# Loading the weight stream of a decoder layer in pairs of units

### Which function is being tuned?

```python
proj = x @ w_in
y_nsa = nsa_attention(proj[...], ...) @ w_branch_nsa
y_mla = mla_attention(proj[...], ...) @ w_branch_mla
x = layer_norm(ALPHA * x + (mg0 * y_nsa + mg1 * y_mla) @ w_mix_out, ...)
x = layer_norm(ALPHA * x + memory_attention(x, mem, mem_w_q, mem_w_k, mem_w_v, mem_w_o), ...)
# PEER: 8 heads, top 16 of 128^2 experts each, by product keys
act = gelu(einsum('chkd,cd->chk', expert_u[e_c], x_c))
out = einsum('chk,chkd->cd', g_c * act, expert_v[e_c])
x = layer_norm(ALPHA * x + out, ...)
```

### What was edited?

The planner now walks in steps of one or two units. Where two neighbouring slots of the same tensor (`PAIRED`) are free together, or nearly (the second at most two units of `freed` later), both go to two neighbouring units, and both carry the later of the two `FREE_AFTER`. Units 0, 1 and the last one stay single, and no pair crosses a unit at which a place opens or closes. `WIDTH` holds each issue's width. SyncE issues one DMA for a pair, into the two slots as one row of 16 KB per partition, on the first slot's semaphore; `landings` gives PE the semaphore and count for either unit. The host lays the pair out in HBM with both rows of a partition behind each other. To make neighbours, `ring_own` and `ring_heads` become one tensor `ring_out`, and `ring_flat` goes behind it in the numbering. The gathers stay single.

```diff
--- before.py
+++ after.py
@@ -127,8 +127,9 @@
 
 
 
-SLOT_X, SLOT_MEM, SLOT_FLAT, SLOT_OWN, SLOT_HEADS, SLOT_MID = (
+SLOT_X, SLOT_MEM, SLOT_OWN, SLOT_HEADS, SLOT_FLAT, SLOT_MID = (
     (RING, RING + 1), (RING + 2, RING + 3), (RING + 4,), (RING + 5,), (RING + 6,), (RING + 7,))
+PAIRED = [(k, k + 1) for k in range(0, RING + 6, 2)]
 SLOTS = RING + 8
 MEM_FROM = UNIT_AT["b1", 0]
 CLOSED = [(0, SLOT_X, LAST["ckv"]), (0, SLOT_FLAT, LAST["w1v"]), (0, SLOT_OWN, LAST["nb3"]), (0, SLOT_HEADS, LAST["mb3"]),
@@ -138,8 +139,10 @@
 def slots_of_units():
 
     freed = {k: k - SLOTS for k in range(SLOTS)}
-    slots, before = [], []
-    for u in range(WEIGHT_UNITS + len(GATHERED)):
+    slots, before, width = [], [], {}
+    events = {start for start, _, _ in CLOSED}
+    u = 0
+    while u < WEIGHT_UNITS + len(GATHERED):
         for start, group, until in CLOSED:
             for k in group if u == start else ():
                 if until is None:
@@ -147,13 +150,31 @@
                 else:
                     freed[k] = until
         slot = min(freed, key=freed.get)
-        slots.append(slot)
-        before.append(freed[slot])
-        freed[slot] = u
-    return slots, before
-
-
-SLOT, FREE_AFTER = slots_of_units()
+        taken = (slot,)
+        for pair in PAIRED if 2 <= u < WEIGHT_UNITS - 1 and u + 1 not in events else ():
+            if slot in pair and all(k in freed and freed[k] <= max(freed[slot] + 2, -1) for k in pair):
+                taken = pair
+        width[u] = len(taken)
+        for k in taken:
+            slots.append(k)
+            before.append(max(freed[j] for j in taken))
+        for k in taken:
+            freed[k] = u
+            u += 1
+    return slots, before, width
+
+
+SLOT, FREE_AFTER, WIDTH = slots_of_units()
+
+
+def issue_of(unit):
+    return unit if unit in WIDTH else unit - 1
+
+
+def landings(unit):
+
+    first = issue_of(unit)
+    return SLOT[first], sum(SLOT[u] == SLOT[first] for u in WIDTH if u <= first)
 
 
 def bucket_rows(core):
@@ -238,17 +259,20 @@
             + [("x2_nat", [P, 512], F32), ("res3", [P, 512], F32), ("key_s", [P, 2, N_KEYS], F32),
                ("cand", [P, TOPK, TOPK], F32), ("pick", [P, 2, TOPK, TOPK], F32), ("x2_rep", [P, D], F32)])
 
+        (x_own, q_t, qn_t, o_nsa, o_mla, merge_nsa, bias), (ring_out,) = overlay(
+            "out", 2 * UNIT, [(n, [P, KD, TOK], F32) for n in ("x_own", "q_t", "qn_t", "o_nsa")]
+            + [("o_mla", [P, HEADS, TOK], F32), ("merge_nsa", [P, KD, TOK], F32), ("bias", [P, STEPS, T], F32)],
+            [("ring_out", [P, 2, UNIT], F32)])
         (flat,), (ring_flat,), (mem_k, mem_v) = overlay(
             "cmp", UNIT, [("flat", [P, 2, CMP_BLOCK, 2 * CMP_PAD], F32)], [("ring_flat", [P, UNIT], F32)],
             [("mem_k", [P, MEM_HEADS, T], F32), ("mem_v", [P, TT, 512], F32)])
 
-        (x_own, q_t, qn_t, o_nsa), (ring_own,) = overlay(
-            "own", UNIT, [(n, [P, KD, TOK], F32) for n in ("x_own", "q_t", "qn_t", "o_nsa")], [("ring_own", [P, UNIT], F32)])
-        (o_mla, merge_nsa, bias), (ring_heads,) = overlay(
-            "heads", UNIT, [("o_mla", [P, HEADS, TOK], F32), ("merge_nsa", [P, KD, TOK], F32), ("bias", [P, STEPS, T], F32)],
-            [("ring_heads", [P, UNIT], F32)])
-        slots = [ring[:, k, :] for k in range(RING)] + [r[:, k, :] for r in (ring_x, ring_mem) for k in range(2)]
-        slots += [ring_flat[:, :], ring_own[:, :], ring_heads[:, :], ring_mid[:, :]]
+        wide = {}
+        for rows, base in ((ring, 0), (ring_x, SLOT_X[0]), (ring_mem, SLOT_MEM[0]), (ring_out, SLOT_OWN[0])):
+            for k in range(0, rows.shape[1], 2):
+                wide[base + k] = rows[:, k:k + 2, :].rearrange("p k c -> p (k c)")
+        slots = [ring[:, k, :] for k in range(RING)] + [r[:, k, :] for r in (ring_x, ring_mem, ring_out) for k in range(2)]
+        slots += [ring_flat[:, :], ring_mid[:, :]]
         x_alpha = sb("x_alpha", [P, KD, TOK])
         merge_mla = sb("merge_mla", [P, KD, TOK])
         ahead = sb("ahead", [P, T])
@@ -437,8 +461,12 @@
 
                     sp.wait_ge(used, max(n for n in range(u) if SLOT[n] in SLOT_MEM) + 1)
                     sp.dma_start(mem_t[:, :, :], a["mem_t"]).then_inc(mem_in, 16)
-                wait_slot_free(sp, u)
-                sp.dma_start(place(u), a["stream"][u, :, :]).then_inc(unit_in[SLOT[u]], 16)
+                if u in WIDTH:
+                    wait_slot_free(sp, u)
+                if u not in WIDTH:
+                    continue
+                rows = a["stream"][u * P * UNIT:(u + WIDTH[u]) * P * UNIT].rearrange("(p c) -> p c", p=P)
+                sp.dma_start(wide[SLOT[u]] if WIDTH[u] == 2 else place(u), rows).then_inc(unit_in[SLOT[u]], 16)
                 if u == 0:
                     for dst, src in const_loads:
                         sp.dma_start(dst, src).then_inc(const_in, 16)
@@ -451,7 +479,8 @@
             def landed(name, m=0):
 
                 unit = UNIT_AT[name, m]
-                pe.wait_ge(unit_in[SLOT[unit]], 16 * (SLOT[:unit].count(SLOT[unit]) + 1))
+                slot, count = landings(unit)
+                pe.wait_ge(unit_in[slot], 16 * count)
                 return place(unit)
 
             def wait_empty(b, stage):
@@ -1352,7 +1381,11 @@
     uv = i["mla_w_uv"][0].reshape(4, P, STEPS, 512).transpose(2, 1, 0, 3).reshape(STEPS, 1, P, UNIT)
     for s in range(STEPS):
         parts[f"uk{s}"], parts[f"uv{s}"] = uk[s], uv[s]
-    return np.stack([parts[n][m] for n, m in STREAM])
+    units = np.stack([parts[n][m] for n, m in STREAM])
+    for u in WIDTH:
+        if u < WEIGHT_UNITS and WIDTH[u] == 2:
+            units[u:u + 2] = units[u:u + 2].transpose(1, 0, 2).reshape(2, P, UNIT)
+    return units.reshape(-1)
 
 
 def shared_arrays(i):
```

### What does the profiler show before the change?

The page is one execution under the profiler, slowest core; times in us unless marked ns, Lnnn a source line. Parts: engine busy times, 40 slices in busy tenths (PEclk is TensorE's granted clock), DMA queues, the critical chain, the costliest instruction groups (busy, mean ns, idle before and its releaser), DMA issues.

```text
span 807.5 us, 7416 instructions; the slowest of 8 cores (805.5 to 807.5 us)
## 1 busy us (share of the span) xinstructions
PE 538.3 (67%) x3160; PEld 237.3 (29%) x3160; DVE 201.4 (25%) x471; ACT 57.0 (7%) x138; POOL 97.3 (12%) x80
## 2 busy tenths in 40 slices
PE   2999999789787775779878566695835042405134
PEld 2866753333342221247322101132422010000000
DVE  0101000220231110100100100145547954170531
ACT  0000000210321010000000000011202000000000
POOL 1000000001000000000000000000041687283000
PEclk9999999899997966779959555598867575555555
DMA  8999999999999999999999999999999999999993
GB/s 267 340 332 321 341 344 345 331 338 339 346 343 330 340 342 344 328 345 344 341 336 337 342 343 347 334 340 341 342 334 330 342 344 342 329 343 338 341 334 118
DMA packets 38160, 267.65 MB, mean 331 GB/s; under 512 B 4950, under 2 KB 5435, under 8 KB 6000
## 3 DMA queue, kind: packets, MB, share of 16 engines
q1 hardware_dynamic: 27936, 199.16, 72.6%
q0 software_dynamic: 9616, 67.85, 24.8%
q10 hardware_dynamic: 576, 0.18, 0.1%
HBM read 266.88 MB, written 0.28 MB: 331 GB/s over the span
## 4 chain that ended last, share of the span: by engine, by line
DMA 57%; PE 33%; DVE 6%; ACT 1%; issue 1%; SPq 0%; POOL 0%; POOLq 0%; DVEq 0%; ACTq 0%
DMA t_ring<-stream 33%; DMA t_ring<-peer_v,t_experts 16%; PE big L534 10%; PE big L547 9%; DMA t_ring_x<-stream 8%; PE acc L499 6%; PE big L836 2%; PE big L672 2%; DVE t_ring L1261 1%; PE acc L521 1%; PE fold L488 1%; DVE t_ring_x L1261 1%; DVE t_partial L993 0%; PE big L595 0%; DVE t_row_sums L1051 0%
## 5 line engine op out<-in xcount | busy, mean ns | idle before, releaser
L836 PE MATMUL big<-t_ring,t_diag 128*32 128x512 f32 x160 | 33.9, 948 | 114.1 <-DVE t_diag L1269 100.0
L1311 POOL DMA_INDIRECT t_ring<-peer_u,t_experts x20 | 31.6, 1578 | 424.4 <-PE acc L499 398.4
L499 PE MATMUL acc<-t_ring,t_x_own 128*32 128x512 f32 x432 | 64.4, 685 | 19.8 <-DMA t_ring<-stream 19.6
L993 DVE STREAM_TRANSPOSE t_partial<-acc 128x512 f32<-128x512 f32 (+1 forms) x37 | 25.9, 700 | 199.0 <-PE acc L499 178.4
L1261 DVE CUSTOM_DVE_ANT_0 t_ring<-t_ring,t_x_rep 128x2048 f32<-128x2048 f32 x20 | 45.7, 2292 | 64.2 <-DMA t_ring<-peer_u,t_experts 58.4
L534 PE MATMUL big<-t_x_all,t_ring 128*128 128x256 f32 x224 | 52.6, 395 | 0.0
L534 PEld LDWEIGHTS big<-t_x_all,t_ring 128*128 128x128 f32 x224 | 43.7, 198 | 9.8 <-issue 3.7
L836 PEld LDWEIGHTS big<-t_ring,t_diag 128*32 128x32 f32 x160 | 4.3, 132 | 141.5 <-DVE t_diag L1269 78.6
L547 PE MATMUL big<-t_ring,t_x_all 128*128 128x512 f32 x96 | 42.8, 599 | 0.0
L499 PE MATMUL acc<-t_ring,t_y_sum 128*32 128x512 f32 x88 | 20.4, 1018 | 11.9 <-DMA t_ring<-stream 11.0
L499 PE MATMUL acc<-t_ring,t_o_mla 128*32 128x512 f32 x104 | 19.7, 855 | 12.1 <-DMA t_ring<-stream 12.1
(11 more groups left out here) (295 smaller groups left out, 595.2 us busy)
## 6 DMA issues: line engine op xcount, KB each, us to landing
t_ring<-stream SPq DMA_DIRECT2D x139, 1024.0 KB, 32.7
t_ring_x<-stream SPq DMA_DIRECT2D x18, 1024.0 KB, 32.9
t_ring_mem<-stream SPq DMA_DIRECT2D x14, 1024.0 KB, 32.3
t_ring_mid<-stream SPq DMA_DIRECT2D x4, 1024.0 KB, 30.0
t_ring_flat<-stream SPq DMA_DIRECT2D x4, 1024.0 KB, 32.2
t_ring_own<-stream SPq DMA_DIRECT2D x4, 1024.0 KB
t_x_all<-x_all SPq DMA_DIRECT2D x1, 2048.0 KB, 11.2
t_mem_t<-mem_t SPq DMA_DIRECT2D x1, 2048.0 KB, 31.6
```

The lines of the kernel that those rows point to most:

```text
L499: mm = pe.matmul(acc[lit(name) % 2][j * TOK:(j + 1) * TOK, :], tokens[:, GRP * m + j, :], w[:, j * 512:(j + 1) * 512], start=m == 0, stop= ...
L836: mm = pe.matmul(big[1][q * TOK:(q + 1) * TOK, :], diag[:, pair % 2, j, :], rows[:, q * 512:(q + 1) * 512], start=pair + j == 0, stop=pair ...
L993: dve.transpose(partial[:, n % 2, 0:cols], acc[n % 2][:, 0:cols]).then_inc(acc_taken[n % 2], 1)
L1311: pool.indirect_dma_start(place(unit), None, a["peer_" + table], bass.IndirectOffsetOnAxis(ap=experts[:, pair, j:j + 1], axis=0)).then_inc ...
```

### How long did it take before?

| | us |
|---|---|
| three runs | 810.49, 811.29, 812.55 (median 811.29) |
| profiled execution, time | 809.87 |
| its span, core 7 (the slowest) | 807.5 |
| the other cores' spans | 805.5 to 807.4 |
| busy: PE, VectorE, GpSimd, ScalarE | 538.3, 201.4, 97.3, 57.0 |

### What happened to the run time?

The edit saved 0.53% of the run time.

| | us |
|---|---|
| changed kernel, median of 4 runs | 806.80 (806.66 to 809.06) |
| kernel before, median of 4 runs | 811.83 (810.49 to 812.55) |
| ratio | 0.9947, 95% interval 0.9935 to 0.9959 |
| profiled execution after, its span | 806.66, 804.9 (cores 802.9 to 804.9) |

The change makes the kernel 0.53% faster, 4.3 us of 811.8 (3.3 to 5.3 by the interval; the ratio goes by the means, 811.7 and 807.3, and the two medians lie 5.0 us apart). Between the two profiled executions it is 809.87 - 806.66 = 3.2 us.

What follows compares the result with a forecast made beforehand. DMA transfer was taken to bound nearly the whole 807.5 us span. Profiled 809.87 us with terms 0 + 0 - 0.8 gave 809.1, or 810.5 on the scale of the runs' median, 1.4 higher; range 804 to 816.

Steps and rivals of the forecast that it cites:

- The bound: Whole kernel: DMA transfer at a mean 331 GB/s fills the span of 807.5 us; PE is no second bound.
- Parts 1 and 2: Stream issues: 83 merged issues save 0 us; pairs waiting for both slots cost 0 us, queue at worst 16.5 us.
- The last stage: 598 to 613 us: the stream gets more rate beside the gathers, `pq3` starts a little earlier, the end unmoved.
- Part 3: Stream rows of 16 KB: 11,952 packets fewer, data packets' overhead regained as waiting, only 1,328 tiny packets save, 0.8 us.
- Rival A: Stream packets: the engine's time per packet counts in full, 5.2 to 7.8 us less, 803.5 to 806.1; chance 0.27.
- Rival B: Stream's long rows travel more slowly, as cores collide more in memory; 8.7 us more, 820.0; chance 0.17.
- Rival C: DMA queue runs dry because PE, late by a pair, frees slots too late; tens of us; chance 0.04.
- Rival D: Stream transfers: each has a fixed time that shows, 83 fewer estimated at 166 us; chance about 0.
- T: Follow-up runs' rival: something is saved for each transfer (issue, completion), so merging alone keeps 0.994 to 0.996; no chance given.
- The sign named for a wrong mechanism: Whole kernel: the prediction is wrong if the mean rate moves by over 0.3% either way.
- The finer sign: Stream queue q1 near 47 us per MB; 46.5 or less speaks for Rival A, 47.6 or more for Rival B.

Runs made afterwards that it cites:

- e5: The kernel before, unedited, measured against itself on a second chip; ratio 1.0002 (0.9972 to 1.0033).
- e11: e4 repeated on a third chip; 1.0003 (0.9987 to 1.0019) of the kernel before.
- e4: The changed kernel's slots and waits, but each pair sent as two DMAs in 8 KB rows; 1.0065 (1.0027 to 1.0102) of the kernel before.
- e7: The changed kernel with a 256-byte HBM gap between the halves of each long row, making 8 KB packets; 0.998 (0.9939 to 1.0021) of the kernel before.
- e8: The kernel before with each stream unit in 4 KB rows, same transfers; 1.0152 (1.0108 to 1.0196) of the kernel before, 12.3 us slower.
- e6: The changed kernel, unedited, measured again on a second chip; 0.9931 (0.9906 to 0.9957) of the kernel before.
- e9: The changed kernel with 25 groups of four units as 4 MB DMAs in 32 KB rows; 1.003 (1.0013 to 1.0047) of the kernel before.
- e12: The kernel before with each unit sent as two DMAs of 64 partitions, rows of 8 KB; 975 us in one run.

### Why the prediction came out as it did

**The bound: right, with a gap.** DMA digits of 9 and the same end of the chain. But I told the reader that PE's third of the chain must not be read as a second bound. That holds at a granted clock of 0.96 in 80 to 240 us; at 0.84 the same program loses 5% of its DMA share there and ends 8 us later (e5). PE is the next bound, by a small margin., at a clock of 1.00, couldn't show it.

**Parts 1 and 2: right.** Issues and waits were to cost nothing: 22.0 us of queue at the least, against a feared 16.5, and e11 at 1.0003 (e4, on another chip, at 1.0065, stays unexplained). The last stage shifted as foretold, by 9.4 us, and without effect: PE's last matmuls of `pq3` start at 603.51 us

```profile
603.51 1.22 PE L528 MATMUL acc<-t_ring,t_x_t 128*32 128x512 f32 x8 [2.10 <-DMA t_ring<-stream]
```

(612.93 before), and in 598 to 613 us the stream has 2.0% left to do, against 13.3%:

```profile
q0 software_dynamic: 658, 4.81, 96.1%
q1 hardware_dynamic: 16, 0.11, 2.0%
```

**Part 3: wrong term, right packets.** The packet count was exact. The step that failed is "a data packet's overhead is regained as waiting. Only the 1,328 tiny packets carry no bytes", with its 0.8 us. It is the other way round: the tiny packets show nothing (e7), the long rows bring 0.84 and 0.88% in 300 to 560 us of two comparisons (6.9 and 7.2 ns a data packet) and 0.5 and 0.34% on two others (4 and 3 ns), and rows of 4 KB cost 8.1 ns for each packet more (e8). What this shows is a price for each packet; whether the DMA engine spends it or the memory that answers it, no run separates. I had argued from the equal price of gathers and stream, 47.2 and 47.1 us per MB. That comparison could not answer the question: both move 8 KB packets, so both carry the same overhead, whatever sets the pace. What speaks to it is a row in which packet size differs and little else does. There was one, and it gave 7 to 10.5 ns, close to what e8 measured.

**Rival A**, a price for each packet that counts in full, came true and had 0.27. Its 5.2 to 7.8 us are more than the 4.3 measured (3.3 to 5.3), while e6 measured 5.6 (3.5 to 7.6). 10,624 data packets at 6.9 to 7.2 ns on 16 engines are 4.6 to 4.8 us. That they come near the 4.3 is in part chance: in 20 to 280 us the gain was 0.3% only, at nearly the same saving of packets and a DMA share of 1.00 in 80 to 240 us; why, stays open.

**Rival B** rested on one window of 12 us with 339.9 GB/s. The same window of core 0 after the change, where nearly all rows are long:

```profile
294.00:306.00 12.00, 6.74 (x46) 3.39 (x42) 2.67 (x8) 1.26 (x4) 0.00 (x0) 0.95 1.01 345
```

345 GB/s, and 344.9 over the eight cores. The 339.9 had been scatter, as the text allowed. **Rival C** is real for groups of four (e9), not for pairs. **Rival D and T**: nothing is saved for a transfer here (e7). The fit that D took from the Trainium skill (DMA: Bandwidth & Descriptors, section Anatomy of one DMA) is of DMAs issued by GpSimd, and the stream is SyncE's.

The Trainium skill (DMA: Bandwidth & Descriptors, section Bandwidth) holds both rules that were weighed. Its limit of about 358 GB/s for a core with its neighbour streaming is not passed by any mean over 300 to 560 us here (all under 344 GB/s), yet it did not make packets free: at 340 GB/s there was still 0.9% to be had. Its 3 cycles of overhead a packet gave 3 us by estimate, nearer to the 4.3 measured than my 0.8.

The measured 806.8 us lie 3.7 below the forecast of 810.5, inside the range of 804 to 816, on the side that had 0.30. That the range holds it is no merit of the sum, whose one term was 0.8 us: its lower end was drawn for rival A. The sign named for a wrong mechanism was met, a mean rate moved by over 0.3% (0.32% between the two profiled executions). The finer sign was too coarse: q1 went from 47.1 to 0.726 x 804.9 x 16 / 199.15 = 47.0 us per MB, above the 46.5 that was to speak for A.

### What carries over to other kernels?

Where DMA engines are busy for 100% of a long stretch, count the packets, not only the bytes: here each cost 3 to 8 ns of engine time, so 8 KB rows in place of 4 KB brought 1.5%, 16 KB rows 0.5 and 0.7% in two measurements and nothing in a third, where cores with a low PE clock set the time, and 32 KB rows in groups of four took more by their waits than they gave. To ask whether an overhead is hidden, compare rows that differ in it; two groups that both carry it can agree either way. Before making a stream coarser, look at the stretch with the least time to landing, on the core with the lowest clock, for that is where the queue runs dry.

### What did the hardware show unexpectedly?

Transfers of 64 partitions were far slower than those of 128: in 100 to 140 us 226 GB/s at a DMA share of 1.02 (e12, core 1) against 345 of the kernel before, (1.019 x 40 x 16) / 9.04 = 72 engine-us per MB against 47 for the whole stream, the packets of both kinds 8 KB. The loss is uneven: in 300 to 560 us the cores of e12 moved 61.9 to 86.6 MB. The Trainium skill (DMA: Bandwidth & Descriptors, section The descriptor swizzle) says that in a 128-partition transfer each engine writes one port of the on-chip memory; with 64 partitions over 16 engines several would share a port, which might explain it, and was not tested.

The granted clock of PE in 80 to 240 us, nearly filled with matmuls (146 to 150 of 160 us busy), was 0.96 on some cores and 0.84 on others of the same execution (e5), and with it went whether the stream or PE set the pace. The two low cores, 6 and 7, were neighbours, while cores 4 and 5 stood at 0.97.
